# Two chained transformer blocks: modulation turned per sixteen tiles, second-block softmax worked in pairs

**Trace summary.** How to read it: one execution, slowest core, us unless ns; L and a number is a source line. 1 busy time by engine, 2 the same in 40 slices (tenths; PEclk the granted TensorE clock), 3 DMA queues, 4 the chain that set the end, 5 groups by cost and what they waited for, 6 DMA issues and landing times.

```text
span 2960.2 us, 45357 instructions
## 1 busy us (share of the span) xinstructions
PE 2797.6 (95%) x19004; PEld 2405.7 (81%) x19004; DVE 1335.3 (45%) x2717; ACT 1310.4 (44%) x2204; POOL 1385.5 (47%) x646
## 2 busy tenths in 40 slices
PE   7999998999999999998999999999997899988998
PEld 5778876688876788886878799989986799876998
DVE  3777767532333211104676753442147442175540
ACT  3254443423524423224464446454464565545663
POOL 3332020244441534343641357768762488632785
PEclk9999999999999999999999999999999999998999
DMA  6332022133334344334420245546643255432454
GB/s 241 116 113 83 29 78 70 60 121 93 114 93 160 121 135 136 115 99 165 136 72 22 65 126 160 157 132 183 185 126 118 78 182 178 146 121 87 140 178 124
DMA packets 103554, 359.48 MB, mean 121 GB/s; under 512 B 11126, under 2 KB 17526, under 8 KB 102840
## 3 DMA queue, kind: packets, MB, share of 16 engines
q1 hardware_dynamic: 103352, 356.60, 38.4%
HBM read 355.51 MB, written 1.05 MB: 120 GB/s over the span
## 4 chain that ended last, share of the span: by engine, by line
PE 81%; DVE 9%; ACT 6%; POOL 2%; issue 1%; DMA 1%; SPq 0%; ACTq 0%; DVEq 0%
PE PS L358 81%; ACT AR L1180 1%; DVE AR L1814 1%; POOL RINGL L2535 1%; DVE AR L1818 1%; ACT AR L1709 1%; ACT WH L1160 1%; DVE AR L1975 1%; DVE SM L1814 1%; ACT XT L1180 1%; DVE SM L2048 1%; DVE AR L2419 1%; PE PS L369 1%; ACT L1180 0%; POOL HTR L2540 0%
## 5 line engine op out<-in xcount | busy, mean ns | idle before, releaser
L2535 POOL TENSOR_TENSOR RINGL<-RING,WH 128x1024 fp32r<-128x1024 f32 (+1 forms) x554 | 1303.7, 2367 | 1467.1 <-ACT WH L1160 1466.7
L1160 ACT ACTIVATE WH<-RING 128x1024 fp32r<-128x1024 f32 (+1 forms) x554 | 568.6, 1035 | 635.9 <-PE PS L358 508.5
L358 PE MATMUL PS<-HTR,WH 128*128 128x256 f32 (+2 forms) x2736 | 808.6, 320 | 0.0
L358 PE MATMUL PS<-HTH,WH 128*128 128x256 f32 (+1 forms) x2336 | 686.0, 320 | 12.1 <-ACT WH L1160 6.9
L358 PE MATMUL PS<-ARR,WH 128*128 128x256 f32 (+2 forms) x2688 | 573.9, 326 | 8.2 <-ACT WH L1160 5.8
L358 PEld LDWEIGHTS PS<-HTR,WH 128*128 128x128 f32 (+1 forms) x2736 | 520.8, 190 | 40.2 <-issue 1.9
L358 PEld LDWEIGHTS PS<-HTH,WH 128*128 128x128 f32 x2336 | 446.3, 191 | 52.1 <-issue 11.6
L358 PEld LDWEIGHTS PS<-ARR,WH 128*128 128x128 f32 (+1 forms) x2688 | 429.3, 192 | 52.5 <-issue 11.0
L358 PE MATMUL PS<-HTH,RINGL 128*128 128x256 f32 (+1 forms) x2336 | 403.5, 315 | 4.8 <-POOL RINGL L2535 4.6
L1180 ACT ACTIVATE AR<-PS 128x512 f32<-128x512 f32 (+7 forms) x402 | 186.0, 485 | 416.6 <-PE PS L358 410.3
L358 PEld LDWEIGHTS PS<-HTH,RINGL 128*128 128x128 f32 x2336 | 342.4, 191 | 34.2 <-POOL RINGL L2535 6.8
(11 more groups left out here) (195 smaller groups left out, 3310.3 us busy)
## 6 DMA issues: line engine op xcount, KB each, us to landing
RING<-w_ada_in SPq DMA_DIRECT2D x96, 512.0 KB, 3.7
RING<-w_up_in SPq DMA_DIRECT2D x88, 512.0 KB, 3.7
RING<-w_gates_in SPq DMA_DIRECT2D x48, 512.0 KB, 3.6
RING<-w_ff_gate_in SPq DMA_DIRECT2D x44, 512.0 KB, 3.8
RING<-w_ff_up_in SPq DMA_DIRECT2D x44, 512.0 KB, 3.7
RING<-w_glu_in SPq DMA_DIRECT2D x32, 512.0 KB, 4.6
RING<-w_ff_down_in SPq DMA_DIRECT2D x32, 512.0 KB, 3.5
RING<-w_in_in SPq DMA_DIRECT2D x32, 512.0 KB, 4.0
```

Source lines behind the costliest of these rows:

```text
L358: return e.matmul(out_, lhsT, rhs, start=start, stop=stop)
L1160: e.activation(RINGS[name][:, j, 0:width], RING[:, b % NSLOT, 0:width], ACT.Copy).then_inc(*a_upper.up(b))
L2535: e.tensor_tensor(RINGL[:, i, 0:width], RING[:, i, 0:width], RINGS[name][:, j, 0:width], ALU.subtract).then_inc(*g_lower.up(b))
```

**Old kernel.**

| what | before |
|---|---|
| time, median of 3 | 2964.51 us (2960.84 to 2964.86) |
| the profiled execution: time, span | 2961.97 us, 2960.2 us |
| TensorE matmul busy | 2797.6 us, 95% of the span, 19004 instructions |
| TensorE weight load busy | 2405.7 us, 81% |
| VectorE busy | 1335.3 us, 45%, 2717 instructions |
| ScalarE busy | 1310.4 us, 44%, 2204 instructions |
| GpSimd busy | 1385.5 us, 47%, 646 instructions |
| mean granted TensorE clock | 0.981 |
| chain that ended last | PE 81%, DVE 9%, ACT 6%, POOL 2%, issue 1%, DMA 1% |

**Reference program.**

```python
# first block, layer l: modulation rows from two vectors of 1024
mod   = silu(c)    @ w_ada[l] + b_ada[l]          # six groups of 1024: shift, scale, gate, twice
mod_c = silu(c_ctx) @ w_ada[l][:, :n*1024] + b_ada[l][:n*1024]
# second block, layer l: 16 heads of 64
#   4 "fox" heads, 4 dilated heads, 8 NSA heads (compressed, selected, window branches)
s = einsum(q, k) * 64 ** -0.5                     # and a mask, a decay or a count
e = where(mask, exp(s - max(s)), 0)
o = (e / max(sum(e), 1e-30)) @ v
# NSA: o = g0 * o_cmp + g1 * o_sel + g2 * o_win, with g = sigmoid of a projection
mix = concat(o_fox, o_nsa, o_dil) @ w_out
```

**Patch.** For the modulation, four groups share one PSUM bank: each strip holds 512 outputs and adds over all eight input tiles, and one turn gives 2048 outputs. The weights are arranged for it on the host, and the last turn moves from ahead of a layer norm into it. In the second block the scale 1/8 goes into the copy of the query tiles, the maximum is reduced with its sign negated, and reciprocal and gate are one instruction for two units. Finished fox and dilated pairs are split straight from PSUM, without a copy to MIX. The rotation has four temporaries instead of two, one mixing step moves from round 23 to 25, and several roundings are issued earlier in ScalarE's stream.

```diff
-        FOLD2 = COL[:, NCOL + 2:NCOL + 4]
+        PICK = COL[:, NCOL + 2:NCOL + 10]
...
             def ada_rows(a):
-                l, g = a // 12, a % 12
-                o = bank(6 + a % 2 if a < 4 or a >= 12 else 6, "ada", a, until=(a_ada, "row", a))
+
+                u = a // 4
+                if a % 4 == 0:
+                    bank(7 if u == 4 else 6, "ada", u, until=(a_ada, "row", u))
+                o = ps("ada", u)
                 pe.wait_ge(*a_ada.to("silu"))
-                for q in range(4):
-                    n, w, _ = load(A["w_ada"][l, 4 * g + q, :, :], 1024, False)
-                    for j in range(2):
-                        c = 64 * (q % 2) + 32 * j
-                        t = mm(o[c:c + 32, :], SCP[:, 2 * q + j, :], w[:, 512 * j:512 * j + 512], q < 2, q >= 2)
-                    t.then_inc(*p_block.up(n))
-                p_block.also("ada", a)
-
-            def ada_turn(a):
-                o = take("ada_turn", a, until=(d_ada, "mod", a))
-                pe.wait_ge(*a_ada.to("row", a))
+                for k in (2 * (a % 4), 2 * (a % 4) + 1):
+                    for half in range(2):
+                        n, w, _ = load(A["w_ada"][u // 3, 16 * (u % 3) + 2 * k + half, :, :], 1024, False)
+                        for j in range(2):
+                            c = 64 * half + 32 * j
+                            t = mm(o[c:c + 32, :], SCP[:, k, :], w[:, 512 * j:512 * j + 512], k == 0, k == 7)
+                        t.then_inc(*p_block.up(n))
+                if a % 4 == 3:
+                    p_block.also("ada", u)
+
+            def ada_turn(u):
+                o = take("ada_turn", u, until=(d_ada, "mod", u))
+                pe.wait_ge(*a_ada.to("row", u))
                 for j in range(4):
-                    t = mm(o[:, 2 * j:2 * j + 2], ROW[a % 2][:, 128 * j:128 * j + 128], FOLD2, True, True)
-                t.then_inc(*p_ada.up("turn", a))
+                    t = mm(o[:, 8 * j:8 * j + 8], ROW[u % 2][:, 128 * j:128 * j + 128], PICK, True, True)
+                t.then_inc(*p_ada.up("turn", u))
...
             def fill(n):
 
                 for _ in range(n):
                     a, lo, hi = ada_at
                     if a < hi:
-                        if a - 2 >= lo:
-                            ada_turn(a - 2)
+                        if a % 4 == 1 and a - 1 > lo:
+                            ada_turn(a // 4 - 1)
                         ada_rows(a)
                         ada_at[0] += 1
 
             def fill_all():
                 fill(100)
-                ada_turn(ada_at[2] - 2)
-                ada_turn(ada_at[2] - 1)
+                ada_turn(ada_at[2] // 4 - 1)
...
                 out_of_strips(o, RSTD, n).then_inc(*p_norm.up("rstd", *nid))
+                if nid == ("m", 1, 1):
+                    fill_all()
...
-            def phase(i):
+            def phase(i, n=3):
                 up_at[0] = phases[i][0]
                 up_end[0] = phases[i + 1][0] if i + 1 < len(phases) else len(blocks)
-                uppers(up_at[0] + 2)
+                uppers([s for s in splits if s >= up_at[0]][n - 1])
...
-            def ada_row(a):
-                act.wait_ge(*p_block.to("ada", a))
-                if a >= 2:
-                    act.wait_ge(*p_ada.to("turn", a - 2))
-                copy(ROW[a % 2], ps("ada", a)).then_inc(*a_ada.up("row", a))
+            def ada_row(u):
+                act.wait_ge(*p_block.to("ada", u))
+                if u >= 2:
+                    act.wait_ge(*p_ada.to("turn", u - 2))
+                copy(ROW[u % 2], ps("ada", u)).then_inc(*a_ada.up("row", u))
...
                         copy(QP[0](h, slice(q0, q0 + 256)), ps("av", l, who, h)[:, 0:256]).then_inc(
                             *a_att.up("av", l, who, h))
+                        if who == "x" and h in (5, 6):
+                            uppers(stage_block["w_gates", l, 0] + h - 5)
...
+                    if k == 7:
+                        uppers(stage_block["w_out", l, 2])
...
+                    if k % 4 == 1:
+                        ahead("w_gates", l, 8 + next_gate[0])
...
-                    phase(2 * l + 1)
+                    phase(2 * l + 1, 2)
...
                 product("w_t0", l, 0)
+                ahead("w_in2", l, FIRST_TILES[0])
...
-                copy(QK[:, i, :], ps("w_in2", l, i)[:, 0:256]).then_inc(*a_mix.up("raw", l, i))
+                copy(QK[:, i, :], ps("w_in2", l, i)[:, 0:256], scale=SCALE2 if i in QUERIES else 1.0).then_inc(
+                    *a_mix.up("raw", l, i))
...
-                    if par and kind != "sel":
+                    if par and kind == "win":
                         b = banks[mix_bank(u)]
                         act.wait_ge(*p_mix.to("value", l, u))
                         copy(MIX[:, o_, :], b[:, 0:256]).then_inc(*a_mix.up("mix", l, u))
 
                 def upper(u):
                     kind, par, q, k, v, o_, br, _ = UNITS[u]
-                    if par and kind != "win":
-                        act.wait_ge(*(d_mix if kind == "sel" else a_mix).to("mix", l, u))
+                    if par and kind == "sel":
+                        act.wait_ge(*d_mix.to("mix", l, u))
                         copy(MP2[0](o_, X), MIX[:, o_, :]).then_inc(*a_mix.up("mp", l, o_))
+                    if par and kind in ("fox", "dil"):
+                        act.wait_ge(*p_mix.to("value", l, u))
+                        copy(MP2[0](o_, X), banks[mix_bank(u)][:, 0:256]).then_inc(*a_mix.up("mp", l, o_))
...
-            def ada_mod(a):
-                l, g = a // 12, a % 12
-                dve.wait_ge(*p_ada.to("turn", a))
-                c = COL_AT["b_ada", l] + 4 * g
-                m = MOD[:, l, 4 * g:4 * g + 4, :]
-                tt(m, ps("ada_turn", a)[:, 0:8].rearrange("p (c n) -> p c n", n=2), bc(COL[:, c:c + 4], 2, 2),
-                   ALU.add).then_inc(*d_ada.up("mod", a))
-                if g // 2 in (1, 4):
-                    dve.wait_ge(*d_ada.to("mod", a))
-                    ts(m, m, 1.0, None, ALU.add).then_inc(*d_ada.up("one", a))
+            def ada_mod(u):
+
+                l, c = u // 3, 16 * (u % 3)
+                b = COL_AT["b_ada", l] + c
+                dve.wait_ge(*p_ada.to("turn", u))
+                tt(MOD[:, l, c:c + 16, :].rearrange("p (i j) n -> p i j n", i=4),
+                   ps("ada_turn", u)[:, 0:32].rearrange("p (j i n) -> p i j n", i=4, n=2),
+                   bc(COL[:, b:b + 16].rearrange("p (i j) -> p i j", i=4), 3, 2), ALU.add).then_inc(
+                       *d_ada.up("mod", u))
+                scales = {0: 8, 2: 32}.get(u % 3)
+                if scales is not None:
+                    m = MOD[:, l, scales:scales + 8, :]
+                    dve.wait_ge(*d_ada.to("mod", u))
+                    ts(m, m, 1.0, None, ALU.add).then_inc(*d_ada.up("one", u))
...
-                dst, tmp = QK[:, i, :], TB[i % 2][:, 0:256]
+                turned = [t for t in TILE_AT.values() if t in ROTATED]
+                n = turned.index(i)
+                dst, tmp = QK[:, i, :], view(17920, 4, 256)[:, n % 4, :]
+                if n >= 4:
+                    dve.wait_ge(*d_mix.to("rot", l, turned[n - 4]))
...
-                        t = e.tensor_reduce(MX[:, u, qt:qt + 1], b[:, w], AXX, ALU.max)
-                    t.then_inc(*d_mix.up("rmax", l, u))
-                    dve.wait_ge(*d_mix.to("rmax", l, u))
-                    ts(NMX[:, u, :], MX[:, u, :], -SCALE2, None, ALU.mult).then_inc(*d_mix.up("max", l, u))
+                        t = e.tensor_reduce(NMX[:, u, qt:qt + 1], b[:, w], AXX, ALU.max, negate=True)
+                    t.then_inc(*d_mix.up("max", l, u))
 
                 def scale(u):
-                    kind, par, q, k, v, o, br, _ = UNITS[u]
-                    pq = PQ[u % 6]
-                    dve.wait_ge(*a_mix.to("exp", l, u))
+
+                    kind, _, q, k, v, o, br, _ = UNITS[u]
+                    rc, dn = RC[:, u:u + 2, :], DN[:, u:u + 2, :]
+                    for n in (u, u + 1):
+                        dve.wait_ge(*a_mix.to("exp", l, n))
+                        if kind == "dil":
+                            pq = PQ[n % 6]
+                            for qt, w in HALVES:
+                                t = e.scalar_tensor_tensor(out=pq[:, w], in0=pq[:, w], scalar=1.0, in1=CNT[:, w],
+                                                           op0=ALU.mult, op1=ALU.mult, accum_out=DN[:, n, qt:qt + 1])
+                            t.then_inc(*d_mix.up("counted", l, n))
                     if kind == "dil":
+                        dve.wait_ge(*d_mix.to("counted", l, u + 1))
+                    e.reciprocal(rc, dn).then_inc(*d_mix.up("rec", l, u))
+                    if br is not None:
+                        dve.wait_ge(*d_mix.to("rec", l, u))
+                        gate = GQ.rearrange("p t (par m) -> p par t m", par=2)[:, :, :, 3 * (o - 2) + br]
```

(77 more changed lines are left out.)

**After the run.** The edit saved 1.8% of the run time.

| what | after |
|---|---|
| time, median of 4 | 2911.05 us (2908.62 to 2916.09); before, on the same chip, 2964.69 us (2960.84 to 2966.73) |
| ratio to before | 0.9823, 95% interval 0.9805 to 0.9841 |
| the profiled execution: time, span | 2916.09 us, 2914.3 us |
| mean granted TensorE clock | 0.987 |

The account below looks back on a forecast made before the run. The prediction took TensorE to bound the kernel, busy for 95% of the span. Its terms 15 + 4 + 12 + 5 = 36 us, less 4 us, gave 2932 us, likely between 2912 and 2950.

Parts of the forecast that it names:

- 5 counted: Roundings moved ahead: they touch TensorE waits of 12.7 us, of which 5 us were counted as gain.
- 4 us that it took off: Deduction of 4 us for pairs now waiting for their second half and early roundings delaying ScalarE's other copies.
- The other two terms: Modulation, 15 us for fold matmuls and 4 us for copied-row waits; second block's attention, 12 us for both layers.
- That TensorE bounds the kernel: Whole kernel: TensorE busy 95% of the span, 81% of the wait chain; gains must remove matmuls or shorten its waits.
- 15 us of the 18.6 us of busy time: Modulation: a quarter of 192 fold matmuls remain, removing 18.6 us; some filled layer-norm gaps, so 15 us counted.
- the wait ahead of the last turn: Modulation: copied-row waits are 7.9 us, 4.5 us ahead of the last turn, which comes one norm later; 4 us counted.
- the links dropped from VectorE: Second block's attention: dropped negations, half the reciprocals and gate products shorten TensorE's waits, 12 us for both layers.
- The way to a slower time: Early roundings hold ScalarE's queue while TensorE waits, some 1 us at 50 places, ending near 2980 us; slower chance 0.06.

**Why the change gained more than forecast.**

The forecast was 2932 us with a range of 2912 to 2950 us; 2911.05 us lies just below it, so the direction held and the size was taken too small. The sum that forecast a gain of 32 us is some 21 us short: 11.7 us in the roundings (5 counted, 16.7 measured), 6.7 us in the split from PSUM with the later mixing step, to which it gave nothing, and 4 us that it took off. The other two terms came out near in size, but neither wholly for the forecast's reason.

**Main cause.** The change gained 53.6 us (2964.69 to 2911.05 us) through three parts of nearly equal size, each run alone on the kernel before: fewer fold matmuls (the small matmuls that turn the modulation rows to columns) 18.1 us (once three weight blocks are rounded ahead of the norm that the last turn moved into), the attention 18.6 us, the roundings moved ahead 16.7 us, each with an interval of 4 to 6 us either way. They add to 53.4 us; attention and roundings together gained 38.0 us. In TensorE's own account, against the profile before, busy time and idle time changed by -14.9 and +1.1 us with the modulation part, by -8.5 and -6.6 us with the attention, by -6.2 and -11.7 us with the roundings, and by -30.7 and -15.2 us with the whole change. Only the modulation part takes matmuls away. In the other two the same 19004 instructions were busy for less time, at mean granted clocks of 0.985 and 0.983 against 0.981 before. That this part of the gain is the clock is read from the traces; no run set the clock by itself.

**That TensorE bounds the kernel** held: it was busy for 95% of the span before and after.

**The fold matmuls.** The forecast took 15 us of the 18.6 us of busy time that should go, because some of the fold matmuls filled gaps, and 4 us for the wait ahead of the last turn. The sum, 19 us, is near the 18.1 us measured. The first term held: with the modulation part and the line for rounded blocks, TensorE's busy time fell by 14.9 us. The second did not: in that kernel the waits for copied rows fell from 7.9 to 3.2 us, but those for modulation weights and for norm tiles grew by 3.2 us each, and TensorE's idle time did not fall. That the sum came so near is in part luck: what the traces show of it makes 13.8 us between the two profiled executions (2960.2 to 2946.4 us). The forecast also missed the price of moving the last turn into the norm. With the modulation part by itself the kernel took 2958.81 us against 2964.33 us, and TensorE stood for 8.6 us behind roundings that came after the norm. One line, which counts three rounded blocks from the ring's head in place of any three blocks, brought that to 0.7 us and the kernel to 2947.13 us against 2965.23 us. The change holds that line among its edits to the roundings.

**The attention.** The forecast took 12 us for the links dropped from VectorE, as waits of TensorE that get shorter, and nothing for the split from PSUM. The links alone (maxima negated in the reduction, reciprocals and gates for a pair), with finished pairs still copied to MIX in SBUF first, measured 11.9 us. The size is right, but only half of it is the forecast's reason: over the second block TensorE's idle time fell by 4.9 us (66.4 to 61.5 us), and the same 6437 instructions were busy for 5.0 us less, which the forecast did not count (the kernel's mean granted clock went from 0.981 to 0.984). The whole part measured 18.6 us. The missing term is the split with the later mixing step, 6.7 us by difference; between the two traces 2.2 us of the second block's idle time and 5.8 us of its busy time go with it. Which of the two edits earned it stays open, as the mixing step was not run by itself, and the nearest reason is weaker than it looks. A subtraction with both inputs in SBUF took 2.13 us while GpSimd was working on its weight blocks, and 0.43 us at most with one input in PSUM. But most of the stall passed to the instructions behind it: for one pair the subtraction, the gate product and four scalings took 2.13, 2.15 and 1.01 us without the split and 0.42, 1.34 and 3.08 us with it, so that the rotation behind them came 4.9 us after the start of the subtraction instead of 5.4 us. In the first attention TensorE's waits for VectorE's tensor-tensor results fell from 4.6 to 0.8 us with the split, and those for exponentials rose from 1.3 to 3.5 us.

**The roundings.** This is the term that the forecast had most wrong: it counted 5 of 12.7 us of waits, and with the earlier roundings alone the kernel gained 16.7 us. Mis-sized were three things: 8.5 us of the 12.7 us went; a batch of convolution taps left out at the end of the projections, which the forecast did not speak of and which was not run by itself, goes with 3.4 us less wait for VectorE's scaled attention weights (4.6 to 1.2 us); and 6.2 us of TensorE's busy time went for the same 19004 instructions.

**The clock.** The forecast priced a wait by its length alone. In this kernel a wait can cost more: behind the 3.3 us ahead of the output projection of the first layer, the next 80 instructions of TensorE took 21.0 us without a further wait at a granted clock of 0.86 (full is 2.4 GHz, the lower level 1.2 GHz); with the wait cut to 1.3 us they took 18.2 us at 1.00. The Trainium skill, page "TensorE: Matmul & The Clock Gate", section "What's actually happening", says that a gate sets the array's clock by how busy the engine has been lately; the stretch at 0.86 behind a wait and at 1.00 without it agrees. But the price is not fixed: in the two kernels with the modulation part alone, with and without the line for rounded blocks, the same wait of 3.3 us was followed by a clock of 1.00 and 18.2 us for the same instructions. The mean clock went from 0.981 to 0.987: time lost to the lower level is at most 0.019 x 2960.2 = 56 us before and 0.013 x 2914.3 = 38 us after. The difference, 18 us, is an estimate of what the clock can have given back. By the fold matmuls' own busy time, 18.9 us less, 11.8 us of the busy time that went are left for the clock; by the 14.9 us that the modulation part took from it at an unchanged clock, 15.8 us are.

**The 4 us taken off** for pairs that wait for their second half, and for copies delayed by early roundings, were not measured apart: the gain of each part is net of them. The way to a slower time, ScalarE held in its queue by early roundings, did not come about: the waits of TensorE for rounded blocks fell from 12.7 to 4.2 us, and those for ScalarE's copies into AR from 31.0 to 28.4 us.

**What to carry to other kernels.**

When work is moved across the head of a prefetch stream, look at what the stream counts from there: here a prefetch counted in blocks that need no rounding silently became none, and hid 12.6 us of an 18.1 us gain. Price a wait of the bounding engine by its length and by the clock that can fall behind it, and treat the second as a chance and not as a constant. Where VectorE and GpSimd share a stage, look at the whole run of instructions on VectorE and not at the one that stalls: here an operand read from PSUM freed one, and those behind it took up most of the stall.

**What the runs showed of the hardware.**

VectorE's subtraction of 128 x 256 with both inputs in SBUF took 0.42 us alone and up to 2.37 us beside a GpSimd tensor-tensor; with one input in PSUM it took at most 0.43 us beside the same GpSimd work. The Trainium skill, page "SBUF — State Buffer", section "Who interferes with whom", says that a VectorE instruction with two SBUF inputs contends with a GpSimd instruction that reads SBUF, that the port pair they share is an exclusive lock, and that the order of issue decides who waits. The trace agrees: one subtraction began 0.53 us after GpSimd's and ended 0.2 us after the first half of GpSimd's 4.91 us for two blocks. With the subtraction reading from PSUM, VectorE's instructions behind it were slowed instead: a gate product of 128 x 4, with both inputs in SBUF, took 1.34 us (the median of the gate products is 0.17 us), and four scalings 3.08 us instead of 1.01 us.

The widths that were doubled cost next to nothing: a reciprocal took 159 ns on 128 x 2 and 168 ns on 128 x 4 (medians).
